# Layer 0 window attention: the key-major scores from one float32 product or from two rounded products

## What was changed

The key-major product in float32 (64 elements, row of maxima and zeros, 128 rows) is replaced by two float32r products that add up in the same bank. The first has the rounded keys twice, one under the other (partitions 0 to 63 and 64 to 127), against the rounded queries above the queries' rounding rest. The second has the keys' rounding rest and a row of ones against the rounded queries and the row of negated maxima. GpSimd now makes two rounded copies of each query block, ScalarE makes the second copy of the keys, and VectorE makes the rests of keys and queries by subtraction. The first pass contracts over 64 rows where it had 128 with zeros, and the zero fills ahead of the loop are gone. GpSimd's copy for a step waits until the chunks of two steps before are scored.

```diff
-    FIRST = 2
+    FIRST, AHEAD = 2, 3
     with Stage(nc, "wat") as st:
         q = [st.sb(f"q{b}", [P, A_GROUP, TALL]) for b in range(2)]
         k = [st.sb(f"k{b}", [P, TALL]) for b in range(2)]
-        q_round = [st.sb(f"q_round{b}", [P, A_GROUP, P], F32R) for b in range(2)]
-        k_round = [st.sb(f"k_round{b}", [P, TALL], F32R) for b in range(2)]
+        q_both = [st.sb(f"q_both{b}", [P, A_GROUP, P], F32R) for b in range(2)]
+        q_row = [st.sb(f"q_row{b}", [VW, A_GROUP, P], F32R) for b in range(2)]
+        k_twice = [st.sb(f"k_twice{b}", [P, TALL], F32R) for b in range(2)]
+        k_lo = [st.sb(f"k_lo{b}", [VW, TALL], F32R) for b in range(2)]
...
-        raw, top, denom, inv = (st.sb(n, [P, A_GROUP]) for n in ("raw", "top", "denom", "inv"))
+        raw, denom, inv = (st.sb(n, [P, A_GROUP]) for n in ("raw", "denom", "inv"))
+        top = st.sb("top", [P, A_GROUP], F32R)
...
             @block.gpsimd
             def _(pool):
-                pool.wait_ge(k_zeroed, 2)
                 for b in range(2):
-                    nc.gpsimd.memset(k[b][A_HD:VW, :], 1.0).then_inc(ones_ready, 1)
+                    nc.gpsimd.memset(k_lo[b][A_HD:VW, :].bitcast(F32), 1.0).then_inc(ones_ready, 1)
                     pool.wait_ge(ones_ready, b + 1)
                 with pool.Fori(0, TURNS) as i:
                     for b in range(2):
                         pool.wait_ge(k_in[b], 16 * i + 16)
                         pool.wait_ge(scored, i * STEPS * A_GROUP + 2 * A_GROUP)
                         st.settle(pool)
-                        nc.gpsimd.tensor_copy(k_round[b][0:A_HD, :], k[b][0:A_HD, :]).then_inc(k_rounded, 1)
+                        if b == 1:
+                            pool.wait_ge(key_scored, i * CHUNKS + AHEAD)
+                            st.settle(pool)
+                        nc.gpsimd.tensor_copy(k_twice[b][0:A_HD, :], k[b][0:A_HD, :]).then_inc(k_rounded, 1)
                         for s, (b_s, blk) in enumerate(PAIR):
                             if b_s == b:
                                 if blk in (0, FIRST):
                                     pool.wait_ge((q_first_in if blk == 0 else q_in)[b], 16 * i + 16)
                                 pool.wait_ge(scored, (i * STEPS + s + 1) * A_GROUP)
                                 st.settle(pool)
-                                nc.gpsimd.tensor_copy(q_round[s % 2][0:A_HD, :, :], q[b][0:A_HD, :, blk * P:(blk + 1) * P]).then_inc(q_rounded, 1)
+                                pool.wait_ge(key_scored, i * CHUNKS + AHEAD + (before[s - 1] if s else -len(keys_of(STEPS - 1))))
+                                st.settle(pool)
+                                nc.gpsimd.tensor_copy(q_both[s % 2][0:A_HD, :, :], q[b][0:A_HD, :, blk * P:(blk + 1) * P]).then_inc(q_rounded, 1)
+                                nc.gpsimd.tensor_copy(q_row[s % 2][0:A_HD, :, :], q[b][0:A_HD, :, blk * P:(blk + 1) * P]).then_inc(q_row_ready, 1)
             @block.tensor
             def _(pe):
                 pe.sem_inc(scored, 2 * A_GROUP)
                 pe.sem_inc(pv_full, 2)
+                pe.sem_inc(key_scored, AHEAD)
                 pe.wait_ge(ones_ready, 2)
-                pe.wait_ge(zeros_ready, 4)
-                pe.wait_ge(q_zeroed, 2 * A_GROUP)
                 pe.wait_ge(const_ready, 2)
                 with pe.Fori(0, TURNS) as i:
...
                             pe.wait_ge(q_rounded, i * STEPS + s + 1)
                             pe.wait_ge(k_rounded, 2 * i + b + 1)
                         pe.wait_ge(max_ready, u + 1)
-                        qb, a = q_round[s % 2][:, h, :], ps_a[h % 2]
+                        qb, kb, a = q_both[s % 2][0:A_HD, h, :], k_twice[b][0:A_HD, :], ps_a[h % 2]
                         if tiles:
-                            nc.tensor.matmul(a[:, at:BANK], qb, k_round[b][:, tiles[0] * P:(tiles[-1] + 1) * P], start=True, stop=False)
+                            nc.tensor.matmul(a[:, at:BANK], qb, kb[:, tiles[0] * P:(tiles[-1] + 1) * P], start=True, stop=False)
                             masked = [(t, m) for t, m in ((blk - 1, 0), (blk + 1, 1)) if t in tiles]
                             for t, m in masked:
                                 c = at + (t - tiles[0]) * P
                                 nc.tensor.matmul(a[:, c:c + P], ident_h[:, :], mask_h[:, m * P:(m + 1) * P],
                                                  start=False, stop=(t, m) == masked[-1])
-                        nc.tensor.matmul(a[:, BANK:BANK + CTX], qb, k_round[b][:, SEQ:TALL], start=True, stop=True).then_inc(scored, 1)
+                        nc.tensor.matmul(a[:, BANK:BANK + CTX], qb, kb[:, SEQ:TALL], start=True, stop=True).then_inc(scored, 1)
                     def rows(s):
                         pe.wait_ge(top_ready, i * STEPS + s + 1)
                         pe.wait_ge(row_ready, i * STEPS + s + 1)
                         for h in range(A_GROUP):
-                            last = nc.tensor.transpose(ps_m[0:1, h * P:(h + 1) * P], top[:, h:h + 1], ident)
+                            last = nc.tensor.transpose(ps_m[0:1, h * P:(h + 1) * P], top[:, h:h + 1].bitcast(F32), ident)
                         last.then_inc(row_full, 1)
                     def chunk(s, c):
...
                         t = keys_of(s)[c]
                         n = before[s] + c
                         if c == 0:
-                            if blk in (0, FIRST):
-                                pe.wait_ge((q_first_in if blk == 0 else q_in)[b], 16 * i + 16)
+                            pe.wait_ge(q_row_ready, i * STEPS + s + 1)
+                            pe.wait_ge(q_split, i * STEPS + s + 1)
                             pe.wait_ge(row_ready, i * STEPS + s + 2)
+                            pe.wait_ge(k_doubled, 2 * i + b + 1)
+                            pe.wait_ge(k_split, 2 * i + b + 1)
                         pe.wait_ge(exp_done, i * CHUNKS + n + 1)
                         mask = {blk - 1: 1, blk + 1: 0}.get(t) if t < NT_X and blk < NT_X else None
-                        last = nc.tensor.matmul(ps_b[n % 2][:, :], k[b][:, t * P:(t + 1) * P], q[b][:, :, blk * P:(blk + 1) * P],
-                                                start=True, stop=mask is None)
+                        nc.tensor.matmul(ps_b[n % 2][:, :], k_twice[b][:, t * P:(t + 1) * P], q_both[s % 2][:, :, :], start=True, stop=False)
+                        last = nc.tensor.matmul(ps_b[n % 2][:, :], k_lo[b][:, t * P:(t + 1) * P], q_row[s % 2][:, :, :],
+                                                start=False, stop=mask is None)
                         if mask is not None:
                             last = nc.tensor.matmul(ps_b[n % 2][:, :].rearrange("p (h q) -> p h q", h=A_GROUP), ident_h[:, :],
                                                     bcast_mid(mask_h[:, mask * P:(mask + 1) * P], A_GROUP), start=False, stop=True)
...
                 act.sem_inc(exp_done, 2)
                 nc.scalar.activation(ident_h[:, :], ident, ACT.Copy).then_inc(const_ready, 1)
                 nc.scalar.activation(mask_h[:, :], const("mask"), ACT.Copy).then_inc(const_ready, 1)
-                act.wait_ge(zeros_full, 1)
-                for b in range(2):
-                    for h in range(A_GROUP):
-                        nc.scalar.activation(q[b][A_HD:P, h, :], zeros[A_HD:P, :], ACT.Copy).then_inc(q_zeroed, 1)
                 with act.Fori(0, TURNS) as i:
                     def sink_part(s):
                         act.wait_ge(diff_ready, i * STEPS + s + 1)
                         nc.scalar.activation(sink_exp[s % 4][:, :], diff[s % 4][:, :], ACT.Exp, scale=A_SCALE).then_inc(sink_exp_done, 1)
+                    def double_k(b):
+                        act.wait_ge(k_rounded, 2 * i + b + 1)
+                        nc.scalar.activation(k_twice[b][A_HD:P, :], k[b][0:A_HD, :], ACT.Copy).then_inc(k_doubled, 1)
+
+                    double_k(0)
                     sink_part(0)
                     for s in range(STEPS):
+                        if s == STEPS // 2 - 2:
+                            double_k(1)
                         act.wait_ge(pv_full, i * STEPS + s + 1)
                         for c in range(len(keys_of(s))):
                             n = before[s] + c
-                            act.wait_ge(key_scored, i * CHUNKS + n + 1)
+                            act.wait_ge(key_scored, i * CHUNKS + n + 1 + AHEAD)
                             nc.scalar.activation(probs[s % 2][:, c, :], ps_b[n % 2][:, :], ACT.Exp, scale=A_SCALE).then_inc(exp_done, 1)
                         if s + 1 < STEPS:
                             sink_part(s + 1)
...
                 dve.wait_ge(sinks_in, 16)
                 nc.vector.tensor_scalar(sink_raw[:, :], sinks[:, :], 1.0 / A_SCALE, None, ALU.mult).then_inc(sink_ready, 1)
                 nc.vector.memset(zeros[:, :], 0.0).then_inc(zeros_full, 1)
-                for b in range(2):
```

(28 more changed lines are left out.)

## What the kernel has to compute

```python
def attend_block(blk):
    ...
    s_win = jnp.einsum('bqhgd,bkhd->bhgqk', qb, kb).astype(jnp.float32) * scale
    s_win = jnp.where(valid, s_win, -jnp.inf)
    s_ctx = jnp.einsum('bqhgd,bkhd->bhgqk', qb, kc).astype(jnp.float32) * scale
    p = softmax_with_sink(jnp.concatenate([s_win, s_ctx], -1), sink_b).astype(v.dtype)
    o = (jnp.einsum('bhgqk,bkhd->bqhgd', p[..., :3 * BLOCK], vb)
         + jnp.einsum('bhgqk,bkhd->bqhgd', p[..., 3 * BLOCK:], vc))

def softmax_with_sink(s, sink):
    m = jnp.maximum(jnp.max(s, -1, keepdims=True), sink)
    p = jnp.exp(s - m)
    return p / (jnp.sum(p, -1, keepdims=True) + jnp.exp(sink - m))
```

## Baseline

| what | value |
| --- | --- |
| median of 3 runs | 3960.32 us (3951.66 to 3962.36) |
| the profiled execution: time, span | 3965.64 us, 3963.8 us |
| TensorE busy over the span | 3206.6 us (81%) |
| mean granted TensorE clock | 0.90 |
| stretch 453 to 865 us (the attention's 40 steps): TensorE busy | 397.42 of 412 us |
| the same stretch: VectorE, ScalarE, GpSimd busy | 181.54, 106.05, 26.00 us |
| the same stretch: granted clock, share of the DMA engines | 0.97, 0.24 |

### One profiled run, no edit

How to read it: one execution, slowest core, us unless ns; L and a number is a source line. 1 busy time by engine, 2 the same in 40 slices (tenths; PEclk the granted TensorE clock), 3 DMA queues, 4 the chain that set the end, 5 groups by cost and what they waited for, 6 DMA issues and landing times. The chain is left out here.

```text
span 3963.8 us, 37650 instructions
## 1 busy us (share of the span) xinstructions
PE 3206.6 (81%) x13602; PEld 1519.8 (38%) x13602; DVE 1275.4 (32%) x1889; ACT 763.0 (19%) x1332; POOL 495.5 (12%) x390
## 2 busy tenths in 40 slices
PE   4499799979828999995197888888887839999990
PEld 0155566654423333331153444444443423333330
DVE  0211244433350000003622666666663340000006
ACT  0100222221101111111122333333331101111112
POOL 0011000001210000001300222222221200000004
PEclk8699899989859999997598999999998959999995
DMA  9621232233219999983500000000003239999955
GB/s 387 242 69 55 54 105 93 83 137 137 85 57 382 372 390 386 360 336 135 189 32 18 8 11 11 11 11 10 8 6 140 95 152 391 381 382 395 368 201 190
DMA packets 180553, 681.39 MB, mean 172 GB/s; under 512 B 40944, under 2 KB 67824, under 8 KB 157648
## 3 DMA queue, kind: packets, MB, share of 16 engines
q1 hardware_dynamic: 149696, 607.60, 39.7%
q0 software_dynamic: 13104, 37.76, 2.7%
q10 hardware_dynamic: 17584, 33.77, 2.4%
HBM read 588.00 MB, written 106.27 MB: 175 GB/s over the span
## 5 line engine op out<-in xcount | busy, mean ns | idle before, releaser
L2034 PE MATMUL moe_ps_g<-moe_wgu,moe_xT 128*64 128x512 f32 x3456 | 792.5, 601 | 10.6 <-DMA moe_wgu<-in_moe_w_up 8.3
L2034 PEld LDWEIGHTS moe_ps_g<-moe_wgu,moe_xT 128*64 128x64 f32 x3456 | 241.0, 138 | 466.0 <-issue 462.9
L2057 PE MATMUL moe_ps_y<-moe_wd,moe_aT 128*64 128x512 f32 x1728 | 391.8, 595 | 1.0 <-DVE moe_aT L2168 1.0
L2168 DVE COPY moe_aT<-moe_ps_a 128x256 f32<-128x256 f32 x108 | 45.8, 424 | 755.3 <-PE moe_ps_a L2044 755.3
L1373 ACT ACTIVATE mla_probs<-mla_ps_b 128x512 f32<-128x512 f32 x320 | 189.7, 595 | 414.3 <-PE mla_ps_b L1271 405.1
L1430 DVE TENSOR_REDUCE mla_top<-mla_ps_a 128x1 f32<-128x1280 f32 x128 | 190.2, 1486 | 87.6 <-PE mla_ps_a L1247 87.5
L1189 POOL TENSOR_TENSOR mla_acc<-mla_acc,mla_probs 128x512 f32<-128x512 f32 x128 | 164.0, 1281 | 431.1 <-ACT mla_probs L1373 431.1
L1247 PE MATMUL mla_ps_a<-mla_k_hi,mla_q_hi 96*128 96x512 f32 (+1 forms) x384 | 113.6, 408 | 124.1 <-DVE mla_q_raw L1412 65.1
L2057 PEld LDWEIGHTS moe_ps_y<-moe_wd,moe_aT 128*64 128x64 f32 x1728 | 119.4, 137 | 224.1 <-issue 216.4
L1278 PE MATMUL mla_ps_o<-mla_probs,mla_v_all 128*64 128x512 f32 x640 | 191.3, 680 | 1.0 <-DVE mla_outs L1452 1.0
L1998 POOL DMA_INDIRECT moe_rows<-scratch_h,ff_tokens x55 | 54.7, 994 | 1082.7 <-PE moe_ps_x L2021 1058.1
(11 more groups left out here) (260 smaller groups left out, 3826.1 us busy)
## 6 DMA issues: line engine op xcount, KB each, us to landing
moe_wgu<-in_moe_w_gate SPq DMA_DIRECT2D x64, 2048.0 KB, 13.1
moe_wgu<-in_moe_w_up SPq DMA_DIRECT2D x64, 2048.0 KB, 18.0
moe_wd<-in_moe_w_down SPq DMA_DIRECT2D x64, 2048.0 KB, 13.5
mods_w<-in_ada_w SPq DMA_DIRECT2D x24, 2048.0 KB, 28.1
scratch_y<-moe_y ACTq DMA_DIRECT2D x216, 128.0 KB, 7.6
scratch_y<-wat_zeros SPq DMA_DIRECT2D x14, 1024.0 KB, 4.5
scratch_y<-wat_zeros SPq DMA_DIRECT2D x26, 512.0 KB, 2.7
out_x<-scratch_x SPq DMA_DIRECT2D x18, 512.0 KB, 4.6
```

What stands on the lines that cost most here:

```text
L2034: last = nc.tensor.matmul(ps_g[n % 2][s * UNIT:(s + 1) * UNIT, :], xT[m % 2][:, k, at:at + UNIT], wgu[b][:, :, k, s * HALF:(s + 1) * HALF] ...
L2057: last = nc.tensor.matmul(ps_y[s * UNIT:(s + 1) * UNIT, (n % 2) * BANK:(n % 2 + 1) * BANK], aT[n % 2][:, j, s_a * UNIT:(s_a + 1) * UNIT], ...
```

## Forecast, written ahead of the run

The prediction took TensorE to set the attention's pace. Gains of 64 us (chunks) and 5 us (start), less 7 us for added work, made 62 us, so 3898 us, between 3878 and 3922 us.

## Timing with the edit

Run time went up by 3.6%.

The kernel became slower: 4106.3 us, the median of four runs (4067.16 to 4120.91), against 3958.03 us before. The ratio is 1.0361, with a 95% interval of 1.0292 to 1.043. The forecast was 3898 us, so both the size and the direction were missed. The profiled execution of the kernel after is the fastest of its four.

The account below looks back on a forecast made before the run.

Parts of the forecast that it names:

- What TensorE loses in work there, the kernel should lose in time.: Attention's 40 steps: TensorE, busy 397.42 of 412 us, sets the pace, so its saved work shortens the kernel.
- The chunk: Attention's key-major product: 0.86 us falls to 0.48 us, saving 0.38 us on each of 168 chunks, about 64 us.
- The start: Attention's first score no longer waits for zero fills of the query tiles; estimated gain 5 us.
- The added copies and subtractions: Added VectorE and GpSimd work: 2 us lost for the keys' rests, 5 us for short steps of two chunks.
- The sum: Whole kernel: 64 + 5 - 7 = 62 us saved, giving 3898 us.
- The strongest way to the other side: GpSimd's later copy, then the subtraction, delay first scores of 40 steps by 1.8 us each: 72 us, time 3970 us.
- The chances: Whole kernel: 0.94 for faster by over 0.3%, 0.03 for within 0.3%, 0.03 for slower.

## Afterwards

### Why the prediction was wrong

The main cause: the change also narrowed the contraction of the first pass, the one for the row maxima, from 128 rows (64 of them zeros) to 64. With the first pass alone put back at 128 rows, and all else of the change kept, the kernel took 3901.84 us, where the changed kernel took 4106.3 and the kernel before 3958.57. With that narrowing alone made in the kernel before, it took 4045.7 us. So the narrow first pass costs 204 us in the changed kernel and 87 us in the one before, and the rest of the change gains 57 us.

It costs in two ways.

- At full clock, TensorE loses about 0.15 us, on average, at each change between a product of 64 rows and one of 128 (or 65): in the traces the weights of the next product are no longer loaded while the last one runs. In the kernel before, the load for a first-pass product began inside the chunk ahead of it, 0.49 us after the chunk's start (577.24 against 576.75 us); with the first pass narrowed, it began only with its own product, 1.01 us after the chunk's start (512.38 against 511.37 us). The masks, chunks and value products have 128 rows (65 in a rounded chunk's second product), so a step of five chunks has 14 such changes. In the kernel before, the narrowing alone took such a step from 11.53 to 13.61 us. In the changed kernel it used up the whole gain of the rounded products: 11.68 us narrow, 9.61 us wide. The Trainium skill, TensorEngine Tiling (Array Packing), section Key Properties, says: "Changing tiling mode (not just tile) drains the TensorE". The Trainium skill, on the same page, section Available Configurations, lists row tiling with 64 rows each as a configuration beside the one without row tiling (128 rows). The traces agree as far as they go, with those late loads and 2.1 us more for 14 changes; that 65 rows cost the same as 128 (11.68 and 11.66 us a step) fits it too. They do not show the mode itself.
- The granted clock fell to 0.5, the 1.2 GHz level. Over the attention's 39 steps it was 0.97 before and 0.74 after, which is (1 - 0.74) / 0.5 x 509.6 us, about 265 us at half clock. One and the same kind of step took 8.64 us at full clock and 15.88 us at half in the changed kernel, 1.84 times as long, so these 265 us would have been about 144, and the clock cost about 120 us. By the same estimate it cost 11 us in the kernel before (24 us at half clock). The four executions of the changed kernel follow it: mean clock 0.869, 0.864, 0.858 and 0.856 over the whole program with 4067.2, 4091.9, 4120.7 and 4120.9 us.

Together, in the profiled executions: the rest of the change took 54 us off the attention's 39 steps (406.6 to 352.1 us, first pass wide), the changes of width brought back about as much (seven steps without any half clock took 73.0 us before, 61.9 with the rounded chunks and a wide first pass, and 73.5 with a narrow one and the second chunk product at 128 rows), and the lower clock put the remaining 100 us or so on top (406.6 to 509.6 us). The split is an estimate. The other executions of the changed kernel ran at a lower clock still, and with them the medians lie 148 us apart, where the profiled pair lies 101.5 us apart.

Point by point:

- "What TensorE loses in work there, the kernel should lose in time." Right as far as it goes: TensorE paced the stage throughout, and its three largest waits within the steps add up to 8.9 us in some 510. The fault lay in counting its work in columns alone.
- The chunk, 0.86 us in float32 against 0.48 us for two rounded products, 64 us over 168 chunks: right. Five times 0.38 us is 1.90 us; with the first pass wide, the step fell by 1.92 us.
- The start, 5 us for the zero fills that go: right. The first product began 7.35 us earlier (439.24 against 446.59 us), 1.88 us of which came ahead of the stage, whose first load was issued at 430.62 instead of 432.50 us; 5.47 us are left.
- The added copies and subtractions, 7 us: about right together, not measured apart. With a wide first pass, which needs yet another copy for each step, the stage gained 54.5 us where 64 less 7 would give 57. The kernel as a whole then took 3901.84 us, close to the 3898 forecast: the other terms held.
- The sum had no term for the first pass. That is the step that failed. The diff changes its two operands from all rows to the first 64, and the prediction does not price it; counted in columns, that work stays the same. It was worth 204 us, more than three times all other terms together.
- The strongest way to the other side was put on GpSimd's copy of the queries, which now waits for the chunks of two steps before, at 1.8 us in each of 40 steps. It did not happen: within the steps none of TensorE's waits names GpSimd. The loss came by a way that had not been thought of.
- The chances, 0.94 for faster, were wrong for the same reason: they stood on the waits alone, and a cost inside TensorE's busy time was not among the possibilities.

What stays open: which of the two, fewer rows or the gaps at the changes of width, does more to the clock. Rows count by themselves: with the second product of each rounded chunk alone widened from 65 to 128 rows and the first pass left narrow, at nearly the same step length (11.66 against 11.68 us), the clock was 0.85 instead of 0.74 and the time 4013.33 us. The effect of the gaps was not tried by itself. Nor is it shown why the clock falls in one step and not in the next.

### What to carry to other kernels

When a diff changes the number of partitions that a matmul contracts over, price it, even if it looks like less work for the same columns: count the places in a step where products of 64 rows and of 128 follow each other (14 here, 2.1 us). Zero rows that fill a product up to the width of its neighbours are not waste: here they cost no time that the runs show and saved 87 us in one kernel and 204 us in the other. To judge such a change, compare the distance between starts of the same two products at full clock, and then the granted clock of the stage; the busy share shows neither.

### What the runs showed of the hardware that was not expected

- TensorE's clock can halve with no idle time in its records. From 530 to 570 us of the changed kernel it was busy for 40.00 of 40 us at a clock of 0.50; the kernel before had pauses of about half a microsecond in several steps (0.46 us ahead of the chunk at 562.72 us, for one) and kept its clock of 1.00 there. The Trainium skill, TensorE: Matmul & The Clock Gate, section What's actually happening, ties the clock to how busy TensorE has been recently. The recorded busy time of these traces does not follow that. In the changed kernel TensorE was busy for 498.55 of 509.61 us at a mean clock of 0.74; with the first pass wide it was busy for less, 330.40 of 352.11 us, at 0.96. With the same columns, the clock of the 39 steps was 0.74 with the first pass at 64 rows and the second chunk product at 65, 0.85 with 64 and 128, and 0.97 with 128 rows throughout.
- A change between 64 and 128 rows costs about 0.15 us at full clock; one between 65 and 128 rows costs nothing that these runs show (steps of 9.61 and 9.58 us). A 64-row product of 256 columns and the 64-row product behind it start 0.22 us apart, where the same two of 128 rows start 0.20 us apart, so nearly all of the cost lies at the change and not in the narrow product.
- Half clock made a step without any pause 1.84 times as long (15.88 against 8.64 us), not twice as long.
